# A transformer layer on eight cores: 21 homes for weight slots, the late modulation groups between the projection tiles, and two transfers of 256 KB per slot

## The chip, the cores and the metric

One Trainium2 chip, eight cores, each running the same program on its own part of the work. A core has a TensorE for matmuls, a VectorE (DVE), a ScalarE (ACT), a GpSimd (POOL) and a SyncE (SP) that here only issues transfers; they share an SBUF of 128 partitions and the 16 DMA engines of the core. The time is device microseconds of the slowest core, and less is better.

## What is computed

One layer of a trunk in float32, for a prompt of 512 positions and for one new position of each of eight samples, with a width of D = 1024:

```
mod = silu(c) @ ada_w + ada_b                      # 6 x 1024 columns: sh1, sc1, gt1, sh2, sc2, gt2
h   = rmsnorm(x, g1) * (1 + sc1) + sh1
q, kv, gates, mq, mk, mv, mo, pu = split(h @ w_in)
o_nsa = sparse attention: compressed blocks, selected blocks, window; gated sum of the three
o_m   = sigmoid(mo) * mlstm(mq, mk, mv, gates)
o_p   = pool_mix(pu)
x   = x + gt1 * (concat(o_nsa, o_m, o_p) @ w_out)
h2  = rmsnorm(x, g2) * (1 + sc2) + sh2
up  = h2 @ w_up                                    # 2 x 2816 columns
x   = x + gt2 * ((silu(conv(up)[a]) * conv(up)[b]) @ w_down)
y   = rmsnorm(x, final_g)
```

Each core owns 64 prompt positions (and two before them) and one sample. It computes keys and values of all 512 positions itself, so nothing passes between the cores, and every core reads all the weights, about 75 MB.

## The kernel before

**Weights as a stream.** The host lays all weights out in the order of their use (`ORDER`, lines 73 to 75) as chunks of 128 x 128. Eight chunks make a slot, 4 KB in each of the 128 partitions, 512 KB in all. There are 143 slots. Three of them (the tiles T_G, T_KC, T_VC) have homes of their own, in buffers that are used only later. The other 140 go round through `raw`, a ring of nine (`RING`, line 83). `PLACE` numbers them from 0 to 139 without the early three. A modulation group (`("ada", c)`, 512 of the 6144 columns) takes four slots; a projection, output or up tile takes one, a down tile 22 chunks of 128, which is two and three quarter slots.

**SyncE** issues one transfer per slot in this order (`load_slot`, line 349). From the tenth on it first waits until the slot nine places earlier has been used up: `sp.wait_ge(slot_done, r - RING + 1)`. The transfer raises `landed[r % RING]` by 16. TensorE waits for that count in `wait_slot` and raises `slot_done` when it has used a slot, by four after the four slots of a modulation group.

**The order of the work** is written out by hand on every engine. TensorE's is:
- Groups 0 to 3 of the modulation, with the norm and the first projection tiles between them as `h` becomes ready. Groups 0 to 3 are needed for `h`; groups 4 to 11 give gt1, sh2, sc2 and gt2, which are first needed behind the output projection. `products(c)` is the matmul of a group, `ada_rows(c)` on ScalarE copies it out of PSUM into `modw`, and `folds(c)` turns it.
- The q tiles, the two key tiles T_MK of the mLSTM, the pool tiles T_PU. Then the page work: GpSimd gathers 16 pages of the sample's cache by indirect transfers, two in flight (`PAGES_AHEAD`), and TensorE waits for all of them (`wait_pages`) before it makes the compressed scores (line 619). Behind the last page GpSimd issues `ffst_t`, which counts in `side_landed`; the DVE waits for that before it reads the pool tiles out of PSUM (line 1264) and raises `pu_read`.
- `products(4)`, the tiles T_MQ and T_MO (`own_tiles`, they wait for `pu_read`), `folds(4)`, T_KW, transposes, T_KS, and the four value tiles (`v_tile`) with the mLSTM's scores and the sample's scores between them.
- Attention of the prompt in six rounds (`PAIRS`: selected and window, three row groups each). A round k is `scores(k)`, then on the DVE a mask and a maximum (line 1460), on ScalarE an exponential (line 1087), then `flips(k - 1)` and `values(k - 2)` on TensorE. Scores k + 1 wait for both exponentials of round k. In these rounds stand also `products(5)` to `products(11)` and their folds (`ADA_STEP`, line 335), and the sample's softmax on its 2048 past positions.
- The output projection, eight slots (`out_rows`), with the sample's values in it; the residual and the second norm.
- The up tiles, 44 slots, in 11 steps of four (line 911). For each step ScalarE copies the result out of PSUM, the DVE does the convolution (lines 1550 to 1568), ScalarE the silu. A step's bank is free again when the step three before it has been copied.
- The down tiles, 22 slots (line 929), then the last norm and the output of `y`.

GpSimd, after the pages, makes two products for the pooled values (line 418), issues the outputs as they become ready, and spreads the late modulation into four matrices (`mats`: gate1, scale2, shift2, gate2) for the DVE.

## Time and profile before

| what | value |
|---|---|
| median of three runs | 370.45 us (368.68 to 372.9) |
| profiled execution, its own time | 374.54 us |
| span of its slowest core (core 3) | 372.5 us |
| spans of the other cores | 360.9 to 372.2 us |
| mean granted TensorE clock, core 3 | 0.917 |
| TensorE busy | 275.6 us (74%) |
| DVE, ScalarE, GpSimd busy | 147.1, 70.3, 44.2 us |
| read from HBM, written | 83.52 MB, 1.25 MB |

All rows are of core 3. Times in them are microseconds from the start of the span. A row of a timeline gives the start, the time from its first to its last instruction, the engine and line, what is written and read, the number of instructions of the same kind, and in brackets how long the engine sat idle before and what released it. A window's row gives TensorE's matmuls, its weight loads, the DVE, ScalarE and GpSimd in this order. "issue" as a releaser means that the profile sees nothing that the engine waited for. A float32 matmul of the source is two MATMUL instructions with a weight load each. Stages by the same clock: projections until the scores of the first round at 179.15 us, attention until the first output row at 229.70 us, the output projection until 245.4 us, the norm until 251.3 us, up tiles until 323.2 us, down tiles until 360.0 us.

### The profile page before, as it was taken

What the parts mean: (1) busy time and instruction counts of PE and PEld (TensorE: products, weight loads), DVE (VectorE), ACT (ScalarE), POOL (GpSimd) and SP (SyncE); (2) the same over time, 40 slices, a digit from 0 to 9 for tenths busy, and PEclk for the clock granted to TensorE, in tenths of its full rate; (3) what the DMA queues carried; (4) which work ended last, traced back from release to release, by engine and by line L of the source; (5) the groups of instructions that cost most, each with busy time, mean ns of one, the idle gap of its engine ahead of it and who ended that gap; (6) DMA issues with size and microseconds to landing.
All of it is one profiled execution on the core that took longest, in us unless ns stands there. A gap on an engine that the chain in (4) does not pass through costs nothing.

```text
span 372.5 us, 10646 instructions; the slowest of 8 cores (360.9 to 372.5 us)
## 1 busy us (share of the span) xinstructions
PE 275.6 (74%) x4771; PEld 240.4 (65%) x4771; DVE 147.1 (39%) x511; ACT 70.3 (19%) x176; POOL 44.2 (12%) x66
## 2 busy tenths in 40 slices
PE   0166879899099999999979797839575666964770
PEld 0135657788088889787658686729575665954760
DVE  1232220663061362430558632243575557630111
ACT  1331120320001110212342561020100100120010
POOL 2000133333530000050500001300000000010000
PEclk9999989999789899999898899988998989889895
DMA  7999688994739211141399999996999999979914
GB/s 191 322 329 340 252 203 223 293 295 135 285 128 280 104 56 58 58 141 50 107 203 293 337 285 327 306 283 194 290 326 329 317 315 296 322 253 259 315 43 29
DMA packets 25005, 85.45 MB, mean 229 GB/s; under 512 B 4228, under 2 KB 4420, under 8 KB 24960
## 3 DMA queue, kind: packets, MB, share of 16 engines
q1 hardware_dynamic: 22512, 78.06, 68.6%
q0 software_dynamic: 2448, 6.72, 6.4%
q8 instruction: 37, 0.61, 0.7%
q14 instruction: 8, 0.07, 0.1%
HBM read 83.52 MB, written 1.25 MB: 228 GB/s over the span
## 4 chain that ended last, share of the span: by engine, by line
PE 54%; DMA 26%; issue 12%; SPq 2%; DVE 2%; ACT 2%; DVEq 0%; POOLq 0%
DMA pbuf<-in_cache,pidx 14%; PE ps L911 14%; DMA raw<-in_weights 12%; PE ps L542 8%; PE ps L929 7%; PE ps L527 4%; PE ps L477 4%; PE ps L860 2%; PE ps L554 1%; SPq L357 1%; PE ps L483 1%; PE ps L760 1%; PE ps L619 1%; PE ps L677 1%; PE ps L667 1%
## 5 line engine op out<-in xcount | busy, mean ns | idle before, releaser
L911 PE MATMUL ps<-lbuf,raw 128*64 128x68 f32 x1408 | 51.9, 243 | 21.7 <-issue 19.8
L911 PEld LDWEIGHTS ps<-lbuf,raw 128*64 128x64 f32 x1408 | 50.4, 156 | 23.3 <-issue 23.3
L929 PE MATMUL ps<-pbuf,raw 128*64 128x68 f32 x704 | 25.1, 238 | 12.0 <-issue 12.0
L929 PEld LDWEIGHTS ps<-pbuf,raw 128*64 128x64 f32 x704 | 24.3, 151 | 12.6 <-issue 12.6
L527 PE MATMUL ps<-hbuf,raw 128*128 128x257 f32 (+1 forms) x128 | 30.7, 400 | 0.0
L542 PEld LDWEIGHTS ps<-raw,hbuf 128*128 128x128 f32 x256 | 28.9, 192 | 1.8 <-issue 1.6
L542 PE MATMUL ps<-raw,hbuf 128*128 128x128 f32 x256 | 29.6, 276 | 0.5 <-ACT fm L956 0.5
L527 PEld LDWEIGHTS ps<-hbuf,raw 128*128 128x128 f32 x128 | 25.1, 199 | 4.0
L477 PE MATMUL ps<-raw,sc 128*32 128x128 f32 x512 | 20.1, 317 | 5.6 <-DMA raw<-in_weights 5.6
L396 POOL DMA_INDIRECT pbuf<-in_cache,pidx x16 | 16.6, 1036 | 63.3 <-DMA pbuf<-in_cache,pidx 32.1
L477 PEld LDWEIGHTS ps<-raw,sc 128*32 128x32 f32 x512 | 17.4, 129 | 8.9 <-issue 8.4
L956 ACT ACTIVATE modw<-ps 128x128 f32<-128x128 f32 (+2 forms) x18 | 6.3, 350 | 82.3 <-PE ps L544 30.8
L483 PE MATMUL ps<-raw,sc 128*32 128x128 f32 x256 | 12.2, 340 | 11.9 <-DMA raw<-in_weights 11.4
L483 PEld LDWEIGHTS ps<-raw,sc 128*32 128x32 f32 x256 | 8.8, 136 | 15.2 <-issue 11.8
L956 ACT ACTIVATE pbuf<-ps 128x268 f32<-128x268 f32 x11 | 4.3, 395 | 66.0 <-PE ps L911 66.0
L1208 DVE TENSOR_TENSOR mod<-ps,par 128x4 f32<-128x4 f32 x8 | 0.9, 156 | 35.4 <-PE ps L498 26.1
L418 POOL TENSOR_TENSOR xbuf<-pbuf,par 128x2048 f32<-128x2048 f32 x2 | 8.1, 4027 | 53.6 <-DVE pooled L1342 52.1
L1576 DVE TENSOR_TENSOR lbuf<-ps,pbuf 128x65 f32<-128x65 f32 x8 | 1.8, 227 | 28.0 <-PE ps L929 27.9
L1460 DVE CUSTOM_DVE_ANT_0 ps<-ps,mbuf 88x512 f32<-88x512 f32 x12 | 8.0, 709 | 12.0 <-PE ps L746 12.0
L860 PE MATMUL ps<-mix,raw 128*64 128x68 f32 x256 | 8.9, 224 | 3.6 <-issue 3.0
L1568 DVE TENSOR_TENSOR pbuf<-pbuf 128x130 f32<-128x130 f32 x11 | 3.3, 296 | 21.1 <-ACT pbuf L1147 21.1
L457 POOL DMA_DIRECT2D out_ffp<-pbuf x1 | 0.6, 557 | 91.5 <-DVE pbuf L1568 91.5
(388 smaller groups left out, 440.3 us busy)
## 6 DMA issues: line engine op xcount, KB each, us to landing
raw<-in_weights SPq DMA_DIRECT2D x140, 512.0 KB, 8.0
xbuf<-in_xT SPq DMA_DIRECT2D x4, 513.0 KB, 9.1
mbuf<-in_mask POOLq DMA_DIRECT2D x1, 528.0 KB, 6.6
kN<-in_weights SPq DMA_DIRECT2D x1, 512.0 KB, 14.8
dt<-in_weights SPq DMA_DIRECT2D x1, 512.0 KB, 19.4
vn<-in_weights SPq DMA_DIRECT2D x1, 512.0 KB, 15.1
par<-in_params SPq DMA_DIRECT2D x1, 492.0 KB, 4.3
plc<-in_place POOLq DMA_DIRECT2D x1, 285.5 KB
```

The costliest lines, as they stand in the source:

```text
L357: sp.dma_start(raw[:, r % RING, :, :], wst[g].rearrange("p (k n) -> p k n", k=KD)).then_inc(landed[r % RING], 16)
L396: V.indirect_dma_start(pg[:, j, :], None, cache, bass.IndirectOffsetOnAxis(ap=pidx[:, j:j + 1], axis=0))\
L418: V.tensor_tensor(tmpv.rearrange("p (j n i) -> p j n i", j=NPG, i=16), pg[:, :, 2 * P:3 * P].rearrange("p j (n i) -> p j n i", i=16), par_ ...
L477: last = mm(ps[strips[i], 6, 0:P], sc[:, k, :], chunk(item, i * KD + k), start=(k == 0), stop=(k == KD - 1))
L483: last = mm(ps[strips[k % 4], 6 + c % 2, i * P:(i + 1) * P], sc[:, k, :], chunk(item, i * KD + k), start=(k < 4), stop=(k >= 4))
L527: last = mm(ps[:, b, 0:cols.stop - cols.start], chunk(item, k), h[:, k, cols], start=(k == 0), stop=(k == KD - 1))
L542: mm(ps[:, V_BANK[t], i * P:(i + 1) * P], h[:, k, i * P:(i + 1) * P], chunk(item, k), start=(k == 0), stop=(k == KD - 1))
L860: last = mm(ps[c, OUT_BANK[m // 4], m % 4 * XP:m % 4 * XP + XN], chunk(item, m)[:, c], mixp[:, k, 0:XN], start=(k == OUT_ORDER[0] and m % ...
L911: last = mm(ps[c, UP_BANK[n % 4], at:at + XN], chunk(item, k)[:, c], h2p[:, k, 0:XN], start=(k == 0), stop=(k == KD - 1))
L929: last = mm(ps[c, DOWN_BANK[m], 0:XN], chunk(item, j)[:, c], f[:, j, 0:XN], start=(j == js[0] and j < FC - 2 and not (m == 1 and j == 0)), ...
L956: return A(out, in_, ACT.Identity, **kw)
L1460: V.tensor_tensor_reduce(s, s, mask[0:RW, i, :], -1.0, 3e38, ALU.add, ALU.min, nmx[:, v % 4:v % 4 + 1]).then_inc(mx_ready, 1)
```

## The change

There are four edits that belong together, and the waits that they need.

1. The order of the weights: group 4 now follows T_MK, group 5 the second T_MK, group 6 T_PU, group 7 T_MO, group 8 T_KW, group 9 T_KS, groups 10 and 11 the two T_MV. TensorE, ScalarE and SyncE follow the same order. T_MQ and T_MO move ahead of the page work. No group is left in the attention rounds. The bias sum of the late groups (`mods_done`) moves ahead of the first round, and GpSimd's copies are split: three matrices before the output of the sample's state, `gate2` after `spv_done`.
2. Twelve slots get new homes in buffers that are free by then, one of them (59, the second T_MV) early, and eleven from slot 74 on. Once a new home has been used it stays in the rotation, so that at the end 21 slots go round. `PREV` says which slot must be used up before a home is filled again; for a new home SyncE waits instead for the buffer's last reader.
3. A slot is loaded by two transfers, chunks 0 to 3 and 4 to 7, with rows of 2 KB; both raise the slot's count, so that a slot has landed at 32.
4. SyncE waits, before it issues slot r, until slot r - 9, which raises the same semaphore, has landed.

```diff
+ADA_AFTER = {T_MK: [4], T_MK + 1: [5], T_PU + 1: [6], T_MO + 1: [7], T_KW: [8], T_KS: [9], T_MV: [10], T_MV + 1: [11]}
+for _t in IN_FIRST + IN_SECOND:
+    ORDER += [("in", _t)] + [("ada", c) for c in ADA_AFTER.get(_t, ())]
+ORDER += [("out", k) for k in OUT_ORDER]
...
+NEW_HOMES = {59: "rows", 74: "keys", 75: "decay", 77: "weights", 78: "values", 79: "squares", 81: "gates", 82: "compressed", 83: "mask",
+             84: "selected", 85: "selected_too", 86: "windows"}
+HOME, PREV = [], []
+_free = deque((i, None) for i in range(RING))
+for _r in range(NSLOT - len(EARLY)):
+    _home, _before = (NEW_HOMES[_r], None) if _r in NEW_HOMES else _free.popleft()
+    HOME.append(_home)
+    PREV.append(_before)
+    _free.append((_home, _r))
...
+            home_free = {"rows": [(rows_ready, 1)], "keys": [(wj_ready, 4)], "decay": [(wj_ready, 4)], "weights": [(num_done, 1)],
+                         "values": [(num_done, 1)], "squares": [(num_done, 1)], "gates": [(new_done, 1)],
+                         "compressed": [(kv_out, 16), (poolp_ready, 1)], "mask": [(mx_ready, 10)], "selected": [(spT_done, 1)],
+                         "selected_too": [(spT_done, 1)], "windows": [(qk_done, 2 * NP), (new_done, 1), (kv_out, 16)]}
...
                 r = PLACE[g]
+                if PREV[r] is not None:
+                    sp.wait_ge(slot_done, PREV[r] + 1)
+                elif r >= RING:
+                    for done, n in home_free[HOME[r]]:
+                        sp.wait_ge(done, n)
                 if r >= RING:
-                    sp.wait_ge(slot_done, r - RING + 1)
-                sp.dma_start(raw[:, r % RING, :, :], wst[g].rearrange("p (k n) -> p k n", k=KD)).then_inc(landed[r % RING], 16)
+                    sp.wait_ge(landed[r % RING], 32 * (r // RING))
+                for four in (slice(0, 4), slice(4, KD)):
+                    sp.dma_start(home[HOME[r]][:, four, :], wst[g].rearrange("p (k n) -> p k n", k=KD)[:, four, :]).then_inc(landed[r % RING], 16)
...
@@ TensorE
             fm_tile(T_MK)
+            products(4)
...
             fm_tile(T_MK + 1)
+            folds(4)
+            products(5)
             pe.wait_ge(in_read, ROTATION.index(T_MK) + 1)
             own_tiles([T_PU, T_PU + 1])
+            folds(5)
+            products(6)
+            pe.wait_ge(pu_read, 1)
+            own_tiles([T_MQ, T_MQ + 1, T_MO, T_MO + 1])
+            folds(6)
+            products(7)
 
             wait_pages(pe)
...
-            products(4)
+            fm_tile(T_KW)
+            folds(7)
+            products(8)
...
             fm_tile(T_KS)
+            products(9)
...
+            products(10)
             v_tile(T_MV + 1, 1)
...
+            products(11)
             v_tile(T_VS, 2)
...
-                if k in ADA_STEP:
-                    products(ADA_STEP[k])
-                if k - 1 in ADA_STEP:
-                    folds(ADA_STEP[k - 1])
@@ ScalarE
             fm_rows(T_MK)
+            ada_rows(4)
             fm_rows(T_MK + 1)
-            act.wait_ge(cmp_strips, 1)
-            copy(cmp4, ps[:, 7, 0:2 * NSEG]).then_inc(cmp_copied, 1)
-            act.wait_ge(cmpA_done, 1)
-            act.wait_ge(qw_ready, 1)
-            copy(scs[:, :], ps[0:NH, 7, NSEG:2 * NSEG], bias=ssx[:, 14:15]).then_inc(scs_ready, 1)
-            ada_rows(4)
+            ada_rows(5)
+            ada_rows(6)
...
+            ada_rows(7)
+            act.wait_ge(cmp_strips, 1)
+            copy(cmp4, ps[:, 7, 0:2 * NSEG]).then_inc(cmp_copied, 1)
+            fm_rows(T_KW)
+            ada_rows(8)
+            act.wait_ge(cmpA_done, 1)
+            act.wait_ge(qw_ready, 1)
+            copy(scs[:, :], ps[0:NH, 7, NSEG:2 * NSEG], bias=ssx[:, 14:15]).then_inc(scs_ready, 1)
@@ GpSimd
-            pool.wait_ge(state_ready, 1)
-            pool.dma_start(o_sC, cnew[:, :, :]).then_inc(out_done, 16)
-            pool.dma_start(o_sm, srow[:, 12:16]).then_inc(out_done, 16)
-
             pool.wait_ge(mod2_ready, 1)
-            pool.wait_ge(spv_done, 1)
-            for a, t in enumerate((16, 32, 24, 40)):
+            for a, t in enumerate((16, 32, 24)):
...
+            pool.wait_ge(spv_done, 1)
+            V.tensor_copy(gate2[:, :, 0:NQ], mod[:, 40:48, 0:1].broadcast_to([P, KD, NQ]))
+            V.tensor_copy(gate2[:, :, NQ], mod[:, 40:48, 1]).then_inc(mats_ready, 1)
```

Also: products(9) waits for `rT_read`, T_KS for the second `kn_read` and uses other PSUM banks, the folds of groups 9 to 11 stand inside the value tiles, the copies in `modw` keep to its first half, and the output `o_kv` has a semaphore of its own.

## Rows read from the trace of the kernel before

**Rows 1.** The page, section 2, busy tenths in 40 slices of 9.31 us, TensorE and DMA
```profile
...
PE   0166879899099999999979797839575666964770
...
DMA  7999688994739211141399999996999999979914
...
```

**Rows 2.** The windows: stretch, length, busy (x instructions) per engine, PEclk, DMA share, GB/s
```profile
...
229.70:245.40 15.70, 11.12 (x314) 10.02 (x316) 2.57 (x10) 0.28 (x1) 2.84 (x8) 1.00 0.96 307
251.30:264.10 12.80, 12.58 (x355) 12.32 (x355) 6.76 (x31) 1.16 (x4) 0.00 (x0) 0.86 0.73 210
264.10:360.10 96.00, 64.28 (x1758) 62.42 (x1759) 43.36 (x207) 8.75 (x27) 1.09 (x2) 0.89 0.91 288
280.00:300.00 20.00, 13.56 (x382) 13.14 (x383) 11.60 (x55) 1.78 (x6) 0.00 (x0) 0.91 0.98 327
...
```

**Rows 3.** The chain of waits in order of time: start us, us, what
```profile
...
179.15 1.17 PE ps L746 x8
...
184.49 11.58 DMA raw<-in_weights
...
```

**Rows 4.** The timeline of TensorE, feed-forward: start us, us, instructions, [idle before <-releaser]
```profile
...
251.33 12.71 PE L911 MATMUL ps<-lbuf,raw 128*64 128x68 f32 x355 [1.80 <-DVE lbuf L1536]
267.87 5.63 PE L911 MATMUL ps<-lbuf,raw 128*64 128x68 f32 x127 [3.84 <-issue]
...
309.53 4.00 PE L911 MATMUL ps<-lbuf,raw 128*64 128x68 f32 x127 [1.00 <-issue]
...
359.95 2.00 PE L940 MATMUL ps<-lbuf,con 128*128 128x65 f32 x16
```

**Rows 5.** The list of waits, TensorE: us in total, times, longest us
```profile
...
PE ps L911 <- issue: 19.8, 9, 3.8
PE ps L929 <- issue: 12.0, 5, 4.7
...
PE ps L477 <- DMA raw<-in_weights: 5.6, 2, 3.0
...
```

**Rows 6.** The page, sections 1 and 3: busy time and instructions, DMA queues
```profile
...
PE 275.6 (74%) x4771; PEld 240.4 (65%) x4771; DVE 147.1 (39%) x511; ACT 70.3 (19%) x176; POOL 44.2 (12%) x66
...
q1 hardware_dynamic: 22512, 78.06, 68.6%
q0 software_dynamic: 2448, 6.72, 6.4%
q8 instruction: 37, 0.61, 0.7%
...
```

**Rows 7.** The timeline of TensorE, page work, products and fold of one group
```profile
...
101.53 3.92 PE L619 MATMUL ps<-pbuf,qw 128*32 128x128 f32 x64 [8.78 <-issue]
105.25 1.96 PE L477 MATMUL ps<-raw,sc 128*32 128x128 f32 x64
...
112.23 0.39 PE L492 MATMUL ps<-con,modw 128*128 128x8 f32 x2
...
```

**Rows 8.** The timelines of GpSimd and the DVE, page transfers and the first read of T_PU
```profile
...
73.42 0.98 POOL L396 DMA_INDIRECT pbuf<-in_cache,pidx  x1 [4.76 <-DMA pbuf<-in_cache,pidx]
...
82.22 1.56 POOL L396 DMA_INDIRECT pbuf<-in_cache,pidx  x1 [5.10 <-DMA pbuf<-in_cache,pidx]
...
89.28 0.94 POOL L396 DMA_INDIRECT pbuf<-in_cache,pidx  x1 [4.23 <-DMA pbuf<-in_cache,pidx]
...
101.82 0.33 DVE L1264 TENSOR_TENSOR u<-ps,plc 128x162 f32<-128x162 f32 x1 [14.94 <-DMA ffst_t<-in_ffn_state]
...
```

**Rows 9.** The timelines of DVE and ScalarE, attention: a maximum, the sample's pass, an exponential
```profile
...
193.27 0.70 DVE L1460 CUSTOM_DVE_ANT_0 ps<-ps,mbuf 88x512 f32<-88x512 f32 x1 [1.17 <-PE ps L746]
...
196.74 2.27 DVE L1394 TENSOR_TENSOR xbuf<-xbuf,sel 8x2048 f32<-8x2048 f32 x1
...
188.87 0.69 ACT L1087 ACTIVATE hbuf<-ps,nmx 88x512 f32<-88x512 f32 x1 [3.29 <-DVE nmx L1460]
...
```

**Rows 10.** The instructions of line 357, SyncE's slot transfers, ns min/median/max
```profile
...
L357 SPq DMA_DIRECT2D raw<-in_weights x140: 327/328/1645, 4.4 to 347.7; - x140
...
```

More of the change, by code:

```diff
@@ L8 @@
+from collections import deque
 from contextlib import ExitStack
@@ L254, in trunk_kernel, with eight @@
                       T_VC: vn[:, :, :].rearrange("p i (a n) -> p (i a) n", a=2)}
+        def eight(buf, at=0):
+            return buf[:, at:at + KD * P].rearrange("p (k n) -> p k n", k=KD)
+        fmf = fm[:, :, :].rearrange("p t n -> p (t n)")
+        home = {i: raw[:, i, :, :] for i in range(RING)}
+        home.update({"rows": eight(mbuf, 4 * S), "mask": eight(mbuf), "selected": eight(xbuf), "selected_too": eight(xbuf, KD * P),
+                     "keys": early_home[T_G], "decay": early_home[T_KC], "weights": eight(wbuf),
+                     "values": eight(vm[:, :, :, :].rearrange("p i h d -> p (i h d)")), "squares": eight(sq[:, :, :].rearrange("p a n -> p (a n)")),
+                     "gates": eight(fmf), "compressed": eight(fmf, FM[T_KC] * T), "windows": eight(fmf, FM[T_KS] * T)})
         early_landed = {t: sem(f"early_landed{t}") for t in EARLY}
@@ L333, in trunk_kernel @@
         UPS = FC // 2
-        ADA_STEP = {0: 5, 1: 6, 2: 7, 3: 8, 4: 9, 5: 10, 6: 11}
+        late = [modw[:, 0, P * (1 + c % 2):P * (2 + c % 2)] for c in range(NADA)]
         OUT_BANK = (4, 6)
@@ L521, in fm_tile @@
                 if t == T_KS:
-                    pe.wait_ge(rT_read, 1)
+                    pe.wait_ge(kn_read, 2)
                 for k in ks:
@@ L621, in _ @@
             last.then_inc(cmp_strips, 1)
-            products(4)
+            fm_tile(T_KW)
+            folds(7)
+            products(8)
             pe.wait_ge(cmp_copied, 1)
             mm(ps[0:NH, 7, 0:2 * NSEG], join[:, :], cmp4, start=True, stop=True).then_inc(cmpA_done, 1)
-            pe.wait_ge(pu_read, 1)
-            own_tiles([T_MQ, T_MQ + 1, T_MO, T_MO + 1])
-            folds(4)
-            fm_tile(T_KW)
             pe.wait_ge(pool_ready, 1)
@@ L975, in ada_rows @@
                 else:
-                    copy(modw[:, c % 2, 0:P], ps[:, 6, 0:P]).then_inc(ada_read, 1)
+                    copy(late[c], ps[:, 6, 0:P]).then_inc(ada_read, 1)
             def shifted(c):
@@ L1067, in _ @@
             slc_rows(1)
+            ada_rows(11)
             v_rows(T_VS, 2)
```

48 lines of the change are left out of this document (27 added, 21 removed).

## The prediction

> **What bounds the kernel now.** I read the page's slices first [rows 1]: TensorE is at 8 or 9 tenths for most of 40 to 215 us, then at 4 to 7, while the DMA engines are at 9 from about 195 us to 345 us and at 1 to 4 through most of 93 to 195 us. The weights' transfers idle while the projections compute, and run flat out afterwards. The windows put numbers to it [rows 2]: from 264.1 to 360.1 us TensorE is busy 64.28 of 96.00 us at a DMA share of 0.91.
>
> In the chain of waits through attention, which begins with the scores at 179.15 us, a slot's DMA stands with 11.58 us [rows 3]: `products` of a modulation group waits for four slots that could be asked for only when earlier groups had released theirs. In the feed-forward the waits have another name. TensorE runs 127 or 128 matmuls, stops, runs 128 more [rows 4]; the list of waits calls the stops "issue", nothing that the profile sees, 31.8 us in 14 stops of up to 4.7 us, while the wait of `products` for slots is named DMA [rows 5]. 128 matmuls with their 128 weight loads are 256 instructions, and the queue "instruction" has 37 packets of 0.61 MB / 37 = 16 KB for 2 x 4771 TensorE instructions, 258 each [rows 6]. I read the stops as TensorE waiting for its own program, which comes through the DMA engines that carry the weights. The name alone proves nothing, since the wait for pages is an "issue" too [rows 7]; the even count does. The first 11 slots, which follow a lull (DMA share 0.73), run without a stop in 12.7 us; the 55 slots from 267.87 to 360.0 us take 92.2 us, 6.7 us per block of four, where a block computes in 4.00 us [rows 2, 4].
>
> **The change, stage by stage.** Slots are numbered without the three early ones; 66 to 73 are the output's, 74 to 139 the feed-forward's. A slot on a busy queue costs 0.524 MB / 327 GB/s = 1.60 us [rows 2].
>
> *Projections, up to 179.15 us.* Seven groups move in, 1.96 us of products and 0.39 us of fold each [rows 7]: 7 x 2.35 = +16.5. Groups 4 to 6 stand ahead of the page work, where TensorE idles 8.78 us: -8.8. But the tiles T_MQ to T_MO + 1, also moved ahead of the pages, wait for `pu_read`, and so for the transfer issued behind the last page: the DVE idles until 101.82 us [rows 8]. Pages go in pairs, each waiting for the pair before; two pairs took 8.8 and 7.1 us (from 73.42, from 82.22), and the three from 82.22 to 101.82 us 6.5 each. Twelve more slots are now asked for between 83 and 105 us: three pairs at 8.8 would be +7, none slowed 0; I take +5, nearer to the slow rows, as the queue is full there. Group 7's slots are asked for late: +2. The wait on ScalarE's queue for the `scs` copy, now behind `fm_rows(T_KW)` and `ada_rows(8)`, holds the mix copies behind it that TensorE's transposes wait for: +1.5. Sum +16. Bounds: +8 (pages unhindered, both waits hidden) and +26 (three pairs at 8.8, products at the low clock, by 5.63 / 4.00 [rows 4] +7, and a round-off of 1).
>
> *Attention, now 50.6 us.* Without products, folds and waits for slots (16.5 and 5.6 us [rows 5] of TensorE) the cycle of scores, maximum, two exponentials and next scores remains. Scores take 1.17 [rows 3], the first maximum 0.70 and two exponentials 0.69 each [rows 9]: 3.3 us a round, six rounds 20; round 0's flips and new scores add 3, the DVE's two passes over 8x2048 at 2.27 us and its small rows 9, ScalarE's two passes over the same columns, at that price, 4, the last flips 3. Together 39, so -12. Bounds -5.6 (only the waits go) and -22 (all of it). TensorE pauses more, and at the low clock a block takes 5.63 for 4.00 us: +2. The bias sum and `ab` move ahead of the first maximum, two short operations; at most one of the small rows, inside the rounding.
>
> *Output projection.* Now 15.7 us with 11.1 busy [rows 2]; slots 66 to 82 lie in SBUF by then. -3, bounds 0 and -4.6. GpSimd copies three matrices ahead of `out_sC` and `gate2` after `spv_done`, covered by all up tiles; bare it would cost the copy, under 1 us.
>
> Up to here +16 - 12 + 2 - 3 = +3: the feed-forward starts at 254.3 in place of 251.3 us.
>
> *SyncE's new waits.* It asks in order; behind each wait stand all later slots. 59 waits for `rows_ready`, 74 and 75 for the fourth `wj_ready`, 77 to 79 for `num_done`, all past before attention. 81 waits for `new_done`, 82 also for `out_kv`, which GpSimd issues well before attention; 83 for the tenth `mx_ready`, 84 to 86 for `spT_done`. These are feed-forward slots, first needed 18 us after attention. The wait for the slot nine places earlier allows 14 us in flight. No cost. On TensorE `fm_tile(T_KS)` now waits for the second `kn_read` and products(9) for `rT_read`, both copies that ScalarE makes ahead of T_KS in any case.
>
> *Feed-forward.* 21 slots lie ready in place of 9. The last 45 are asked for from 255.5 us on and have landed at 255.5 + 45 x 1.60 + 2 = 330 us. Two transfers per slot mean rows of 2 KB. The software queue, mostly pages of such rows, moved 6.72 MB in 6.4%, 282 GB/s, the weights' queue 78.06 MB in 68.6%, 305 GB/s [rows 6]: at worst 8%, 6 us over 45 slots, so 336 us. The rest is the pace of a block: at best 4.6 us, as in the first 11 slots; at worst the present 6.7. I take the middle, 5.6, since the program's packet finds transfers of half the size ahead of it: 12.7 + 13.75 x 5.6 = 90, less 2 for the blocks after the last landing. TensorE ends at 254.3 + 88 = 342 in place of 360.0 us: -18. The tail of 12.5 us behind it stays.
>
> The rule for that middle is in the Trainium skill, DMA: Bandwidth & Descriptors, section Queues, rings and completion order: an engine turns to another queue only after a whole packet. By that rule alone the wait halves; without it 6.7 would stand. The same page's rules for kernel authors ask for 1 MiB and more per transfer, and its fit puts 2.0 us on each: paid in series, an estimate by that page, 53 more transfers would cost 106 us. The trace disagrees for a full queue, 1.60 us per transfer of 512 KB.
>
> **The sum.** Span 372.5 - 18 = 354.5 us. The profiled run took 374.54 us, 4.1 more than the median of 370.45. The difference off the median gives **352 us**.
>
> **The rivals.**
> *A, the forecast*: 352 us, own range 346 to 358. 0.52.
> *B, the program's wait nearly goes* (blocks of 4.6 us): 254.3 + 12.7 + 63 = 330, held by the last slot at 330 to 336 and its work: TensorE ends near 335, 25 less, 345 us. For it: no stop in the first 11 slots. Against: traffic stays heavy until the last slot. 0.22.
> *C, halving does nothing for the program.* Then more slots in flight only make it wait longer, and TensorE settles at the weights' rate whatever lies in SBUF: it has some 17 slots left when the last one lands (333 us), 17 x 1.05 = 18, ends at 351, 9 less: 361 us. For it: blocks now take 6.7 us, close to the 6.4 of four slots. 0.12.
> *D, the second transfer of a slot isn't free*, which ends slower. The place is SyncE's issue, for slots 87 to 139, asked for from 237 us on with a lull of 7 us around the norm. At p us per slot the last lands at 237 + 53p + 9. TensorE now ends at 360.0, some 4 us of work after the last slot, so it decides from p = 2.08, an issue of 1.04 us. At 1.1 us per issue the last lands at 363: 377 us. An issue takes 0.33 us in the median, which is against it, and 1.65 at most [rows 10]. 0.06.
> *E, nothing to see*: the projections reach +26, attention gives only 5.6, the output stage nothing, and C's pace holds. That is C's 361 and up to 22 more, of which slots landing meanwhile give half back: 372 us. 0.08.
>
> The range leaves out D and E: 340 (B with the pages unhindered) to 364 us. A kernel like this can be told from no change at about 1%. Faster 0.86, same 0.07 (most of E), slower 0.07 (D and the rest of E).
>
> **What would show it.** Right: no product under attention and its DMA pieces gone from the chain; first scores near 195 us, first output row near 236, feed-forward near 254; DMA share well above 0.5 in 85 to 115 us; blocks of 128 matmuls with stops of 1 to 2 us and a period near 5.6. Wrong: stops still of 3 to 4 us (C); stops gone and the DVE or a slot ahead of TensorE (B); issues above 1 us in series on SyncE (D); first scores beyond 205 us (E), or an attention of 45 us, which would mean that a round costs more than 3.3.

## The result, and the profile after

The change makes the kernel **slower**: 382.93 us median of 4 runs (380.4 to 384.39) beside 371.67 of 4 runs of the kernel before, ratio 1.032, 95% interval 1.022 to 1.042. The forecast was 352 us, in a range of 340 to 364. In some executions the cores of one die run at a lower granted clock and take some per cent longer; the times and ratios of the experiments leave these out, so that of some kernels one or two executions remain and no interval.

The page of the profiled execution after (380.4 us, span 378.3, core 7) has these slices. Each digit is the busy share of 9.5 us in tenths.

```profile
PE   0156899999319989999997884994994658665990
PEclk9999999989657978999999586697689888898985
DMA  7999889899998871986999410399689999999003
```

The PEclk row is the granted TensorE clock in tenths of full speed, 5 being the lower of its two levels. The lull of the weights' transfers that stood at 93 to 195 us [rows 1] is filled but for one slice (142 to 151 us). TensorE has a hole at 95 to 113 us, its clock is low there and in attention (slices from 208 to 246 us), and the DMA engines now have their lull in attention (4, 1, 0 and 3 tenths, 208 to 246 us).

To see where the time goes I read the starts of the stages, and the last landing of a weight slot, on every core, and took the mean over the eight (each good to about 1 us). The first profiled execution of before, on which the prediction's rows rest, took 374.54 us; a second one, of the unchanged kernel, took 368.04, near the times of the same kernel beside all later experiments (368.0 to 369.2).

| mean of 8 cores, us | first scores | first output row | feed-forward starts | last slot landed | TensorE's last down matmul | end |
|---|---|---|---|---|---|---|
| before, first profile | 177.7 | 230.3 | 251.4 | 352.9 | 357.3 | 367.7 |
| before, second profile | 173.7 | 226.2 | 246.4 | 345.8 | 350.2 | 360.0 |
| after | 201.4 | 247.4 | 264.3 | 348.1 | 364.3 | 374.1 |
| homes alone | 177.2 | 227.6 | 250.2 | 340.0 | 355.0 | 364.4 |
| homes and groups, one transfer | 199.6 | 245.8 | 263.0 | 342.3 | 358.6 | 367.9 |
| split alone | 176.3 | 228.1 | 248.7 | 351.9 | 355.5 | 365.1 |

Against the second profile the end is 14 us later, against the first 6; the difference of the medians, 11.3, lies between. The slowest core, whose rows stand below, is the worst case: where an argument rests on a size, the mean of the cores is given too.

**Projections.** TensorE's timeline after, [idle before <- releaser] at the end of a row:

```profile
99.41 3.64 PE L519 MATMUL ps<-raw,sc 128*32 128x128 f32 x64 [5.24 <-DMA raw<-in_weights]
111.69 7.63 PE L598 MATMUL ps<-hbuf,raw 128*64 128x82 f32 x128 [8.64 <-DVE zs L1319]
```

The wait for pages, 8.78 us before [rows 7], is gone under that name, and 8.64 us stand at the own tiles instead, which now come ahead of the pages and wait for `pu_read`, raised by the DVE with its last read of the pool tiles (into `zs`). The chain of waits shows what `zs` waited for (start, us, what):

```profile
94.18 8.31 DMA pbuf<-in_cache,pidx
103.70 7.21 DMA ffst_t<-in_ffn_state
111.69 7.63 PE ps L598 x128
```

The transfer behind the last page lands at 110.9 us where the DVE was released at 101.8 before [rows 8]. And the products of group 6, just ahead of the own tiles, wait 5.24 us for slots on top.

**Attention.** TensorE's timeline (five of its rows), and the DVE's:

```profile
203.59 1.11 PE L800 MATMUL ps<-fm,qo 64*88 64x256 f32 x8
209.34 0.64 PE L831 MATMUL ps<-con,pc 88*31 88x88 f32 x6 [3.68 <-DVE pc L1435]
212.54 2.01 PE L800 MATMUL ps<-fm,qo 64*88 64x256 f32 x8
215.56 2.62 PE L814 MATMUL ps<-hbuf 88*64 88x88 f32 x32
231.34 2.01 PE L800 MATMUL ps<-fm,qo 64*88 64x256 f32 x8 [5.83 <-ACT hbuf L1143]
```

```profile
223.61 2.27 DVE L1455 TENSOR_TENSOR xbuf<-xbuf,sel 8x2048 f32<-8x2048 f32 x1
225.92 2.27 DVE L1456 TENSOR_REDUCE ssx<-xbuf 8x1 f32<-8x2049 f32 x1
228.23 0.67 DVE L1457 TENSOR_REDUCE ssx<-lbuf 8x1 f32<-8x513 f32 x1
229.07 0.68 DVE L1521 CUSTOM_DVE_ANT_0 ps<-ps,mbuf 88x512 f32<-88x512 f32 x1
```

The DVE's passes over 2048 columns stood beside the groups' products before [rows 9]; now the maxima of the next pair wait behind them, and the next scores wait 5.83 us for the exponentials made from these. With these pauses the granted clock falls: in the mean it is 0.75 from 203 to 250 us on this core (0.64 to 0.75 over the cores, 0.83 to 0.92 in the attention before), and the same 8 score matmuls take 2.01 us at the lower level, 1.11 at the upper.

**Feed-forward.** TensorE's list of waits (total us, times, longest) and its chain from 284 us on:

```profile
PE ps L960 <- issue: 19.7, 8, 3.8
PE ps L598 <- DVE zs L1319: 8.6, 1, 8.6
PE ps L978 <- issue: 4.6, 1, 4.6
```

```profile
286.76 4.12 PE ps L960 x65
290.88 3.50 issue
294.38 5.63 PE ps L960 x127
300.02 1.94 issue
301.95 4.00 PE ps L960 x128
305.96 3.85 issue
309.80 6.79 PE ps L960 x127
...
341.66 4.56 issue
346.22 21.15 PE ps L978 x611
```

Blocks of 128 again, seven of the nine stops of 2 to 4.6 us and two of under half a us, from 294.38 to 330.82 us five blocks at 7.3 us each. In the mean of the cores a block took 6.8 us from the first stop to the last landing; counted the same way it was 6.7 and 6.5 in the two profiles of before, so this core is the slow end. From 346.22 us on, 611 matmuls (19 slots) run without a stop; the last slot lands 4.6 us into this stretch, at 350.8 us on this core.

The stops don't lie where slots begin. A slot is 32 matmuls, and the last stop falls in the middle of one:

```profile
341.08 0.58 PE L978 MATMUL ps<-pbuf,sq 128*64 128x68 f32 x13
346.22 1.17 PE L978 MATMUL ps<-pbuf,sq 128*64 128x68 f32 x18 [4.56 <-issue]
```

So TensorE wasn't waiting for weights there. The packets of the queue "instruction" say what for. On this core they landed at 285.4, 293.1, 300.5, 308.4, 315.4, 323.4, 329.5, 336.3 and 344.7 us, and the nine stops ended at 286.8, 294.4, 302.0, 309.8, 316.9, 324.8, 330.8, 337.7 and 346.2. Over all cores each of the 82 stops of the feed-forward ended 1.2 to 1.6 us after such a packet of 16 KB had landed. TensorE stops because the next 256 instructions of its program aren't there.

The windows on both sides of the last stops (us, busy us of PE, PEld, DVE, ACT, POOL with counts, granted clock, DMA share, GB/s):

```profile
284.00:342.00 58.00, 38.14 (x1019) 37.06 (x1019) 33.48 (x161) 4.76 (x16) 0.00 (x0) 0.87 1.01 308
342.00:367.40 25.40, 21.18 (x612) 21.00 (x611) 5.28 (x26) 3.40 (x9) 1.08 (x2) 0.88 0.30 95
```

That is 58.00 us / 1019 = 57 ns per matmul, stops included, beside the transfers, and 21.15 / 611 = 35 ns in the free run, at about the same clock.

### The profile page after: what moved, and what is told of

It reads as the page before. It is cut to its first block, busy times and chain, and to the rows that moved or that the text cites. A ratio compares the mean times of both kernels' runs of the same rounds, so it can differ in the third digit from the quotient of the medians.

```text
span 378.3 us, 10918 instructions; the slowest of 8 cores (366.6 to 378.3 us)
## 1 busy us (share of the span) xinstructions
PE 285.4 (75%) x4771; PEld 249.6 (66%) x4771; DVE 147.3 (39%) x511; ACT 70.9 (19%) x176; POOL 43.4 (11%) x66
## 4 chain that ended last, share of the span: by engine, by line
PE 57%; DMA 21%; issue 9%; DVE 5%; SPq 3%; ACT 3%; POOL 0%; DVEq 0%; ACTq 0%; POOLq 0%
PE ps L960 14%; DMA pbuf<-in_cache,pidx 14%; PE ps L584 8%; PE ps L978 6%; DMA raw<-in_weights 5%; PE ps L569 4%; PE ps L814 3%; PE ps L519 3%; SPq L394 2%; PE ps L913 2%; PE ps L598 2%; DMA ffst_t<-in_ffn_state 2%; PE ps L800 2%; PE ps L672 1%; PE ps L823 1%
## 5 line engine op out<-in xcount | busy, mean ns | idle before, releaser
L960 PE MATMUL ps<-lbuf,raw 128*64 128x68 f32 x576 | 24.3, 248 | 16.5 <-issue 16.5
L960 PEld LDWEIGHTS ps<-lbuf,raw 128*64 128x64 f32 x576 | 22.7, 160 | 17.4 <-issue 17.4
L584 PE MATMUL ps<-raw,hbuf 128*128 128x128 f32 x192 | 22.6, 279 | 0.0
L598 PE MATMUL ps<-hbuf,raw 128*64 128x82 f32 x192 | 10.1, 284 | 8.6 <-DVE zs L1319 8.6
L598 PEld LDWEIGHTS ps<-hbuf,raw 128*64 128x64 f32 x192 | 9.8, 179 | 9.3 <-DVE zs L1319 9.1
L800 PE MATMUL ps<-fm,qo 64*88 64x256 f32 x48 | 10.3, 566 | 6.2 <-ACT hbuf L1143 6.2
L814 PEld LDWEIGHTS ps<-hbuf 88*64 88x64 f32 x192 | 10.9, 182 | 4.2 <-issue 3.8
L814 PE MATMUL ps<-hbuf 88*64 88x88 f32 x192 | 12.1, 298 | 1.2 <-ACT hbuf L1005 1.2
L978 PE MATMUL ps<-pbuf,raw 128*64 128x68 f32 x320 | 12.3, 241 | 0.0
L978 PEld LDWEIGHTS ps<-pbuf,raw 128*64 128x64 f32 x320 | 11.9, 154 | 0.0
```

The source lines that it names most:

```text
L584: mm(ps[:, V_BANK[t], i * P:(i + 1) * P], h[:, k, i * P:(i + 1) * P], chunk(item, k), start=(k == 0), stop=(k == KD - 1))
L598: last = mm(ps[c, 3, i * (NW + 1):(i + 1) * (NW + 1)], chunk(item, k)[:, c], h[:, k, W0:T], start=(k == 0), stop=(k == KD - 1))
L800: one = mm(ps[0:RW, g, cols], qf[hr[g], i * RW:(i + 1) * RW], fm[hr[g], FM[(T_KS, T_KW)[r]], cols], start=True, stop=True)
L814: last = mm(ps[hr[half], (2, 5)[g], c * RW:(c + 1) * RW], pr[0:RW, 2 * (u % 2) + g, c * P + half * HD:c * P + (half + 1) * HD], diag[0:RW, ...
L960: last = mm(ps[c, UP_BANK[n % 4], at:at + XN], chunk(item, k)[:, c], h2p[:, k, 0:XN], start=(k == 0), stop=(k == KD - 1))
L978: last = mm(ps[c, DOWN_BANK[m], 0:XN], chunk(item, j)[:, c], f[:, j, 0:XN], start=(j == js[0] and j < FC - 2 and not (m == 1 and j == 0)), ...
```

## The experiments

All ratios are to the kernel before, run beside it on the same chip. Where stages are compared, times are means over the eight cores.

### 1 to 4. The parts of the change

(1) homes and groups, a slot in one transfer:

```diff
-                for four in (slice(0, 4), slice(4, KD)):
-                    sp.dma_start(home[HOME[r]][:, four, :], wst[g]...[:, four, :]).then_inc(landed[r % RING], 16)
+                sp.dma_start(home[HOME[r]], wst[g]...).then_inc(landed[r % RING], 16)
```

(2) as 1 with `NEW_HOMES = {}`: the groups' move alone. (3) the kernel before with the 21 homes and SyncE's new waits: homes alone. (4) the kernel before with only the two transfers.

> The change with one transfer of 512 KB per slot again; the 21 homes and the moved groups stay. Theory P (program fetch): the size of a transfer doesn't matter to TensorE's stops, and the cost of the change sits in the moved groups; ratio to before 1.02 to 1.035, the stops in the feed-forward as in the changed kernel (period per 128 matmuls 7 to 7.6 us), first scores again near 200 us. Theory S (the split costs, by rows of 2 KB or by SyncE's 280 issues in place of 140): most of the loss goes, ratio 1.00 or below, period 6.7 us or less.

> Only the moved groups: nine homes, one transfer of 512 KB per slot. Theory P: the projections end some 20 us later (first scores near 200 us in place of 178), attention is shorter by 5 to 8 us, and with nine slots ahead the feed-forward takes what it took before (109 us from its first matmul to the last); ratio 1.02 to 1.04. Theory S: the groups are neutral, their time moves and nothing else, ratio 0.99 to 1.01.

> Only the 21 homes: the groups stay in attention, one transfer of 512 KB per slot. Theory P: the DMA queue is full through attention, so the new homes fill only as fast as slots come (1.6 us each) and TensorE in the feed-forward stays tied to the same queue until the last slot lands; ratio 0.98 to 1.00, with a stretch without stops at the end only if slots lie ahead. Theory H (homes bring what they were built for once the split is away): ratio 0.96 or less. A loss above 1.01 would mean that SyncE's waits for the new homes hold back slots.

> The kernel before with each slot loaded by two transfers of 256 KB and nothing else. Theory P: ratio 1.00 to 1.01, the period of a block of 128 matmuls in the feed-forward unchanged near 6.7 us, so that halving a transfer doesn't halve the program's wait. Theory S: ratio 1.02 or more. My prediction's step (the wait halves): ratio 0.97 or less, period 5.6 us.

| | us (before: 368.1) | ratio |
|---|---|---|
| 1 homes + groups | 374.99, 372.74 | 1.016, no interval |
| 2 groups alone | 384.77, 381.9 | 1.044 (1.028 to 1.060) |
| 3 homes alone | 370.12, median of 10 | 1.006 (1.002 to 1.010) |
| 4 split alone | 370.58, 370.18, 372.13 | 1.011 (0.996 to 1.025) |

The loss comes from the groups' move. The homes alone give nothing; beside the moved groups they give back some 2.8 points of 4.4. The split takes 1.6 points more (from 1 to the full change), alone it can't be told from nothing. Both differences rest on the two executions of (1).

The table of stages shows why. The moved groups bring the feed-forward's start from 250.2 to 263.0 us, the homes bring the last landing forward (340.0 for 345.8), and TensorE does not follow: 4.4 us behind the last landing before, 15 with the homes. The split slows the transfers themselves. The page's queue rows of (1) and of the change (packets, MB, share of 16 engines), the spans being 372.8 and 378.3 us:

```profile
q1 hardware_dynamic: 22512, 78.06, 64.0%
```

```profile
q1 hardware_dynamic: 42672, 78.07, 70.4%
```

78.06 MB in 0.640 x 372.8 us is 327 GB/s, in 0.704 x 378.3 us 293, but these are single cores. In the mean of the cores it is 325 GB/s in (1) and 301 in the change. With rows of 4 KB the other kernels stand between 310 (the first profile of before) and 324, and the split alone at 305. So rows of 2 KB cost up to 7% of the rate. From 284 to 336 us, the engines full in both, the means are 322 and 308 GB/s. The last landing comes 5.8 us later (348.1 for 342.3), the end 6.2.

### 5. The feed-forward without transfers

```diff
+                if r >= 87:
+                    return
...
-            else:
+            elif PLACE[g] < 87:
                 (the wait for the slot)
```

> The changed kernel, but the feed-forward's slots from the 88th ring slot on are neither loaded nor waited for, so from the start of the feed-forward no weights move and TensorE computes with whatever lies in its buffers. The feed-forward's stops ('<- issue', 24.3 us in 9 waits after the change) are then left to the program's own packets alone. Theory P (traffic): a fetch is slow because weights move beside it: the stops shrink under 1 us each, a block of 128 columns takes 4.0 to 4.6 us as in the last 21 us of the changed kernel, and the feed-forward goes at 1.1 us for each slot. Rival F (the fetch is slow by itself, in whatever order the program lies): stops of 2 to 4 us stay between blocks, with nothing moving. Either way the time falls by 15 us or more, since about 50 slots less are loaded: the time is not what this run is for, the rows of TensorE are.

351.14 us (ratio 0.952, 0.942 to 0.961). The row of 284 to 342 us:

```profile
284.00:342.00 58.00, 53.77 (x1699) 53.42 (x1694) 40.59 (x197) 9.09 (x26) 1.08 (x2) 0.96 0.02 5
```

Not one "issue" stop is left in the feed-forward, 1699 matmuls (53 slots) take 53.77 us, 1.01 us a slot, the one wait of length is 4.00 us for the DVE, and the stage runs from 266.2 to 337.8 us. The same instructions, and the same 37 packets of program, are there, and a packet takes 1.0 us to move where it took 1.1 in the change. So the stops are the program's packets *when weights move beside them*, as the prediction had read from the even count of 128, and what the weights lengthen is the time before a packet starts. The time itself says nothing, since 53 slots less are loaded.

### 6. Fewer slots in flight

```diff
+                if r >= 87:
+                    sp.wait_ge(landed[(r - 2) % RING], 32 * ((r - 2) // RING + 1))
```

> The changed kernel, and SyncE holds back each transfer of the ring's slots from the 88th on until the slot two before it has landed, so at most two slots are queued behind a program packet. Theory B (backlog): a packet of the program waits for all transfers queued before it, so with two slots in flight in place of three or four the stops fall from 2.4 to 1 to 1.5 us, blocks take some 5.5 us, and the time falls by 4 to 8 us. Rival R (the packet's wait does not depend on how much is queued, only on whether anything moves): stops stay at 2.7 us on average, blocks at 7 us or more; time unchanged within 3 us, or slower by 3 to 10 us when the DMA engines run dry between two slots. I hold R likelier (0.65).

401.46 us, ratio 1.089 (1.078 to 1.099). The waits of TensorE and the window, on the slowest core:

```profile
PE ps L962 <- issue: 9.5, 6, 2.2
PE ps L962 <- DMA raw<-in_weights: 7.9, 5, 2.5
```

```profile
284.00:342.00 58.00, 39.01 (x1042) 36.56 (x1043) 34.97 (x168) 6.34 (x18) 1.08 (x2) 0.88 0.74 205
```

A stop is 1.6 us on this core, 2.7 on that of the change. That alone would not settle it, since TensorE now waits for slots too (30 us in all, in the mean of the cores) and a packet can land unseen in that time. The packets themselves do. Means of the cores, in the feed-forward:

| | stops | one stop, us | from a stop's end to the start of the next program packet, us | 128 matmuls, first stop to last landing, us |
|---|---|---|---|---|
| before, first and second profile | 13.5, 13.1 | 2.2, 1.9 | 4.0, 3.9 | 6.7, 6.5 |
| split alone (4) | 13.3 | 1.9 | 4.2 | 6.8 |
| homes and groups, one transfer (1) | 9.9 | 1.8 | 3.8 | 6.5 |
| after | 10.3 | 2.3 | 4.1 | 6.8 |
| at most two slots in flight (6) | 6.3 | 1.1 | 2.3 | 7.5 |

With at most two slots in flight a packet starts 1.8 us earlier; with transfers half as long, and as many bytes queued, it starts no earlier. So the wait depends on what is queued, and I had held the independent wait likelier; that was wrong. TensorE's own speed hardly matters to this pace: from 284 to 336 us of (1), four cores at a granted clock of 0.73 to 0.77 made 993 matmuls in the mean, the four at 0.87 to 0.92 made 1008. The time was forecast wrongly too (4 to 8 us faster by theory B): the transfers fall to 205 GB/s, which costs far more than the stops give back.

### 7 and 8. Half as many instructions

The feed-forward's pairs of matmuls, with weights of 128x64 each, as one with 128x128, in the kernel before (7) and with the homes (8):

```diff
-                            for c in hr:
-                                last = mm(ps[c, UP_BANK[n % 4], at:at + XN], chunk(item, k)[:, c], ...)
+                            last = mm(ps[:, UP_BANK[n % 4], at:at + XN], chunk(item, k), ...)
```

> The kernel before, where the output half of each slot's up and down matmuls is done in one matmul of 128 rows in place of two of 64, so the feed-forward has half as many TensorE instructions and half as many program packets. Theory L: before the change the last slot lands at 360 of 372 us whatever TensorE does, since the ring of 9 refills at the rate at which TensorE empties it only up to the DMA engines' 330 GB/s; feed-forward from 251 us on needs about 56 slots, of which 9 lie there: 47 x 1.6 us = 75 us, so the last would land at 326 us if TensorE never held it up, and the end could come at 340. Expected by it: half the stops, a block of four slots at 6.4 us (DMA's pace) in place of 6.7 with its slot waits: time 355 to 364. Rival M: full-width matmuls take twice as long each (weight load of 128 columns in place of 64), so that the blocks take the same 6.5 us and the time stays at 366 to 372.

> The homes alone (modulation groups stay where they were, one transfer for a slot: 370.1 us measured, ratio 1.006), and with it the full-width matmuls of the feed-forward. With homes alone the last slot landed at 341 us of the span, and some 19 slots were left for TensorE, which had fallen behind by its stops. Theory P: halving the program packets brings TensorE close behind the landings, so that 5 to 8 slots are left at 341 us and the time is 353 to 360 us: the homes pay only once TensorE keeps up. Rival M: as in the run before, full width is no faster for TensorE, and the time stays at 366 to 372.

489.37 us (ratio 1.327, 1.318 to 1.336) and 494.33 (1.338, 1.331 to 1.346). Groups of instructions by form (busy us, mean ns), and the window, both of (7):

```profile
L910 PE MATMUL ps<-lbuf,raw 128*128 128x68 f32 x704 | 150.4, 421 | 1.8 <-DVE lbuf L1535 1.8
```

```profile
284.00:342.00 58.00, 58.00 (x274) 58.00 (x273) 16.83 (x80) 2.38 (x8) 0.00 (x0) 0.50 0.47 156
```

The stops are gone and TensorE never pauses, but a full-width record takes 150.4 / 704 = 214 ns where one of half width takes 37 (51.9 us / 1408 before), and the granted clock is 0.50 throughout, on every core. The rival had the direction and not the size. The 2112 instructions less that TensorE has make 29 program packets of 37, 8 fewer, which is 2112 / 256. The expectation of (7) put the last landing of before at 360 us; that is TensorE's last down matmul, and on that core the last slot landed at 356.

### 9. The kernel before, a second profile

> The kernel before, unchanged, for a second profile of it: the first one took 374.54 us, 4 to 6 us above the medians of all later runs of the same kernel (368.5), so the prediction's rows may come from an execution that is not typical. Theory T: the typical execution has first scores and feed-forward start where the first profile had them (178 and 251 us, means of the cores) and a shorter feed-forward, with blocks of 6.2 to 6.4 us in place of 6.7 and the last slot landed near 346 us: time 366 to 371. Rival: the stages are all shorter in proportion.

368.04 us for the profiled execution. All stages up to the feed-forward were 4 to 5 us earlier, the feed-forward 2 us shorter: neither theory cleanly. The forecast's sum, made against the first profile, started from one that was late by 7.7 us in the mean of the cores.

### 10 and 11. The own tiles' wait

In the kernel of (1), `zs` gets its own semaphore, so that the own tiles don't wait for the transfer behind the last page; (11) also computes one slot in four of the feed-forward at full width.

```diff
-                    pool.dma_start(zs[:, :, 0:POOL_STATE], plst).then_inc(side_landed, 16)
+                    pool.dma_start(zs[:, :, 0:POOL_STATE], plst).then_inc(zs_landed, 16)
...
-            dve.wait_ge(side_landed, 64)
+            dve.wait_ge(zs_landed, 16)
```

> The change with one transfer per slot (375.0 us measured), and the VectorE waits for the pooling state's own transfer, issued after the sixth page, in place of all four side transfers, the last of which is issued behind the last page. In the changed kernel the own tiles, now ahead of the page work, waited 8.6 us on TensorE for it. Theory W (the pages' transfers, slowed by the slots that stand beside them, set the projections through this wait): the wait goes, TensorE does the own tiles while the pages land, page work starts when the last page has landed or right after the group ahead of it, first scores come 6 to 9 us earlier (near 192 as a mean of the cores), and of that half reaches the end, as the feed-forward goes at the weights' rate: time 366 to 371 us. Rival Q: the wait just moves to the page work, where TensorE then stands for the same 8 us; first scores stay at 198 to 200, time 373 to 376.

> As the kernel with the own wait, and one in four of the feed-forward's slots computed with full-width matmuls (128 rows in place of twice 64): 12.5% fewer TensorE instructions and program packets. All slots at full width had run with TensorE at 0.5 of its clock and 213 ns a matmul. Theory P: at one in four the clock holds at the level it had, the full-width slot costs 1.7 us in place of 1.05, and a stop comes only every 4.6 slots: period per four slots 6.2 in place of 6.9, 4 to 8 us faster than the kernel with the own wait. Rival K (any full-width matmuls bring the clock down): the feed-forward's granted clock falls to 0.5 to 0.7 and the time rises by 15 us or more.

372.74 us (before 368.5) and 375.18, one execution each. TensorE's waits of (10) from 95 to 205 us:

```profile
PE ps L518 <- DMA raw<-in_weights: 12.4, 2, 6.3
PE ps L830 <- DVE pc L1435: 3.7, 1, 3.7
```

The wait of 9.5 us is gone, and in its place `products` waits 12.4 us for slots (5.5 in (1)): first scores 197.6 for 199.6 us. So the rival of a moved wait was right in kind, with the groups' slots and not the pages as the next late thing.

### 12 to 15. One slot in four, or in two, at full width

(12, 13) the homes alone and every fourth slot at full width, (14) the same without homes, (15) homes and every second.

```diff
+                        halves = (slice(0, P),) if jj and side else hr
...
-                    for c in hr:
+                    for c in (slice(0, P),) if m % 4 == 3 else hr:
```

> The homes alone (370.1 us), and one in four of the feed-forward's slots at full width. Theory P: the last slot lands at 340 us (mean of the cores) in any case, TensorE is 4 to 8 us closer behind it: 362 to 367 us, faster than both kernels. Rival K: the clock falls, 385 us or more.

> The homes alone and one in four feed-forward slots at full width, once more, for an interval: its one undisturbed run took 363.5 us where the homes alone take 370.1 and the kernel before 369. Theory P (the program's packets hold TensorE back, so that the homes' earlier landings are not used): 361 to 366 us, ratio 0.98 to 0.99. Rival: the 363.5 was a chance low, and it is 368 to 371 like the homes alone.

> The kernel before, with one in four feed-forward slots at full width and nothing else. Before, the last slot landed some 4 us ahead of TensorE's last down matmul, so a quicker TensorE finds few slots to work on, but it also empties the ring of nine earlier. Theory P and ring (TensorE's stops set when slots come free, and so when the loads are issued): the blocks of four slots go from 6.4 to 6.9 us to 6.1 to 6.4, feed-forward 2 to 6 us shorter, time 363 to 367 us. Rival L (at nine slots the loads are at the DMA engines' own pace and TensorE only follows): within 1 us of the kernel before, 368 to 370; then only homes and fewer packets together gain.

> The homes alone, and every second feed-forward slot at full width: a quarter fewer TensorE instructions and packets than in the homes alone, at 0.5 x 0.9 us more of matmuls per slot at the full clock (3.9 for two of them measured 2.0 us against 1.1 a slot). Theory P: if packets were all, the last landing stays at 337 to 340 us and TensorE ends 6 to 9 us behind it: 358 to 364 us. Rival K (power, or whatever lets the clock fall when all slots are at full width, where it stood at 0.5): the granted clock in the feed-forward falls under 0.85 and the time is 370 us or more.

(12) has one execution, 363.51 us; repeated as (13) the ratio is 1.003 (0.998 to 1.007), and none of its eight executions was under 366.6, so the 363.5 was a chance low. (14) 1.001 (0.996 to 1.006). (15) 371.97 and 369.5, no gain, though not one "issue" stop was left in its feed-forward. At one in four the clock held (0.92 to 0.93 over the cores), and in (14) the list of waits has slots where the feed-forward's "issue" stood, none of which is in its first seven lines any more:

```profile
PE ps L930 <- DMA raw<-in_weights: 5.6, 8, 1.4
PE ps L912 <- DMA raw<-in_weights: 4.5, 7, 1.1
```

So without homes TensorE's pace and the transfers' are close to each other, and relieving one meets the other. With homes TensorE ended 13.0 us behind the last landing (351.7 for 338.7) in place of 15.0: a full-width slot saves packets but costs 2.0 us of matmuls in place of 1.1, which eats most of it. No version that computes the whole layer beats the kernel before.

### 16 and 17. What the moved groups cost

In the kernel of (1): 28 slots of the moved groups loaded as one row of 128 (16), or the first 4 of each group's 32 matmuls done (17).

```diff
+                rows = slice(0, 1) if g in LATE_SLOTS else slice(0, P)
...
+                    ks = range(1) if c > 4 else range(KD)
```

> The change with one transfer per slot, but of the 28 slots of the seven moved groups one row of 128 is loaded, so 14.6 MB less moves before the first scores; the groups' matmuls stay, on stale numbers. In the change the first scores came at 200 us (mean of the cores), 23 us later than before. Theory D (transfers: pages, own tiles and groups' slots all wait on the busy queues): first scores come back to 185 us or earlier, with the 9.5 us wait of the own tiles gone. Rival M (the groups' matmuls on TensorE are the price): first scores stay at 193 us or later. Attention and feed-forward are not what this run is for; the time falls with the bytes.

> The change with one transfer per slot, all slots loaded and waited for, but of each moved group's 32 matmuls of 128 columns the first 4 are done. Theory D (transfers set the projections): first scores at 195 us or later. Rival M (the groups' matmuls, 7 x 1.7 us saved here on TensorE, 2.5 at the low clock): first scores at 188 or earlier. Between the two both matter, and the two runs give each its share of the 23 us.

Four cores of (16) and six of (17) stood at a lower clock, 0.76 to 0.81 over 60 to 200 us where (1) had 0.89 to 0.95. I compare only the others: four of (16), at 0.92 to 0.95, and two of (17), at 0.89 and 0.90. Windows of core 4 of (1), core 4 of (16), core 0 of (17):

```profile
60.00:200.00 140.00, 123.37 (x1544) 107.29 (x1543) 43.65 (x96) 21.69 (x61) 26.86 (x27) 0.91 0.82 256
```

```profile
60.00:200.00 140.00, 129.19 (x1640) 109.37 (x1640) 51.56 (x122) 26.22 (x76) 34.34 (x40) 0.94 0.54 169
```

```profile
60.00:200.00 140.00, 118.34 (x1219) 99.06 (x1215) 50.02 (x119) 24.46 (x70) 31.41 (x37) 0.89 0.81 267
```

First scores on these: 200.8, 186.3 and 187.8 us. The four usable cores of (16) have them at 183.1 to 187.6 us, so without the bytes some 14 us of the delay go, at a slightly better clock than in (1). The other usable core of (17) has them at 195.9, so without the matmuls 4 to 12 us go. Both matter; the bytes look like the larger part, but with so few cores this points to the split and does not measure it.

## Why the prediction was wrong

| step | forecast us | first profile to after, mean of cores |
|---|---|---|
| projections, to the first scores | +16 | +23.7 |
| attention with its clock | -12 + 2 = -10 | -6.6 |
| output projection | -3 | -4.2 |
| feed-forward to TensorE's last matmul | -21 | -5.9 |
| profiled run of before to its median | -4 | -3 to -6 (medians 371.67, 368.5) |
| profiled run of after to its median | 0 | +2.5 (380.4 to 382.93) |

**The failed step** is the pace of the feed-forward, "I take the middle, 5.6, since the program's packet finds transfers of half the size ahead of it". Measured: 6.8 us in the mean of the cores (7.3 on the slowest), no better than the 6.7 and 6.5 before. In the prediction's own term that is 13.75 x 1.2 = 16.5 us, of the 15 by which the stage missed its -21. What the prediction called rival C (the halving does nothing, TensorE settles near the weights' rate, 18 us of slots left at the last landing) is what happened: TensorE had 16.2 us left at the last landing, in the mean. C had 0.12. Its 361 us missed too, since its last landing at 333 us came at 348: the start 10 us later than forecast, and a rate of 301 to 308 GB/s where 327 was assumed.

The rule that bore that middle (the Trainium skill, DMA: Bandwidth & Descriptors, section Queues, rings and completion order: an engine turns to another queue only after a whole packet) may hold as it stands; what fell is my step from it to transfers. The program's packet starts 4.1 us after TensorE resumed, 2.3 with at most two slots in flight (6), and two transfers of 256 KB queue as many bytes as one of 512 (4.2 us in 4, 3.9 to 4.0 before). The trace speaks against another page: the Trainium skill, Runtime: NRT & Kernel Launch, section Instruction fetch mechanics, has instructions come in 16 KiB blocks of 256, which the even 128 pairs bear out, and calls the fetch hidden; here the fetch stood for 24.3 us of the slowest core of the changed kernel and for nothing once the weights were still (5).

**Projections**, the second miss, +23.7 for +16. The work moved in was about right in size: seven products and folds take some 18.7 us for the 16.5 forecast. The credit was wrong: "-8.8", the page gap filled by groups. The gap was filled and reopened at the own tiles (8.64 us), since the transfer behind the pages came 9.1 us later, not 5, and the slots of group 6 were late by 5.24 us, where the prediction had 2 for group 7. The low clock of the pauses, kept for the bound of +26, was there in fact: 128 own-tile matmuls took 7.63 us, 4.76 before.

**Attention.** The shortest round of the slowest core took 4.3 us (scores at 218.10 and 222.43), of which 0.9 is the low clock of its scores, against the forecast's 3.3. The DVE's passes (223.61 to 228.90, 5.3 us) and the small softmax (3.68 us) come to the 9 us that were counted, but TensorE's waits between them go with the low clock, which I had put at 2 us: of the six score blocks (L800) four take 2.01 us in place of 1.10, and of the six turns behind them (L814) two take 2.62 and one 2.41 in place of 1.43, 7 us together, not all of it on the path.

**SyncE's new waits**, costed at nothing. Its list of waits after has

```profile
SPq L394 <- DVE nmx L1521: 20.4, 1, 20.4
```

for the tenth of the twelve maxima (slot 83), behind 12.2 us for slot 81 and ahead of 5.6 us for slot 84. All later slots stand behind these, which is the DMA lull at 208 to 246 us. No run took this wait away by itself, so its price stays open; with TensorE 15 to 16 us behind the last landing an earlier landing alone would have found no taker.

**Split.** Rival D had the place wrong (SyncE's issue) and the sign right: a second transfer isn't free, by its rows of 2 KB. The prediction's "at worst 8%, 6 us over 45 slots" is about what was measured (up to 7%, the last landing 5.8 us later), but it stood only in the last landing of 336 us, which decided nothing in the sum.

**The bound.** 0.86 for faster rested on one mechanism counted twice: the homes' gain and the quicker blocks both needed TensorE to keep up, which is one condition. My own bounds up to the feed-forward (+26 - 5.6) with rival C's pace gave a kernel slower than before, and I gave that corner 0.08 for no change and less for a loss.

## What to carry to other kernels

When a stage has an engine and the transfers at nearly the same pace (6.5 to 6.7 us and 6.4 per four slots here), more buffers move only the landings; see first how many slots the engine has left when the last one lands, and what holds it then. Work moved from where it hides behind short waits (attention) to where TensorE is busy all the time (140 to 178 us of the projections before, 38.0 of 38.0 us) costs its whole length and its bytes, and the place it leaves gets pauses, and here the low clock with them. Keep rows of a transfer long: halving them cost 4 to 7% of the rate and shortened no wait.

## What the runs showed of the hardware

- A long unrolled program on TensorE is itself a load on the DMA engines: 256 instructions a packet of 16 KB, 37 packets. A packet takes about 1.1 us to move, and TensorE runs on 1.2 to 1.6 us after it has landed (all 82 stops in the feed-forward of the changed kernel). Beside full weight traffic the next one starts 3.8 to 4.3 us after TensorE resumed, with at most two slots in flight after 2.3; the stops are up to 4.6 us each in the changed kernel, and none is left without traffic.
- A record of a float32 matmul with 128x128 weights and 68 columns cost 214 ns at a granted clock of 0.50 and 126 at 0.94 (12.1 us / 96 in kernel 12); two with 128x64 cost 2 x 39 ns there (15.0 / 384). With all slots at full width the granted clock was 0.50 for the whole feed-forward, with TensorE busy without a pause; with one in four it was 0.94 there (core 2 of 12). I had expected a low clock from pauses only, and no run shows why it fell here.
- The profiled execution of the same kernel varied by 6.5 us (374.54 and 368.04), spread over its stages, which is more than the 5.9 us between the first profile of before and that of the change.
